# A two-layer trunk on one core: the order in which its SBUF tiles lie

### What does this kernel compute?

```
for l in range(DEPTH):                                   # 2
    h = rms_norm(x, attn_norm_w[l])
    x = x + hybrid_mixer(h, ...)     # one product with w_in (1024 x 2304), attention and short conv, w_out
    h = rms_norm(x, ffn_norm_w[l])
    if l % 2 == 0:
        x = x + swiglu(h, dense_w_gate[0], dense_w_up[0], dense_w_down[0])       # width 3584
    else:
        x = x + moe_swiglu(h, router_w[0], moe_w_gate[0], moe_w_up[0], moe_w_down[0])   # top 2 of 8
return rms_norm(x, final_norm_w)
def swiglu(h, w_gate, w_up, w_down):
    return (jax.nn.silu(h @ w_gate) * (h @ w_up)) @ w_down
```

### Which lines change?

Two blocks of declarations move; no instruction does, and none is added or removed. The mixer's region, and the experts' tiles that share it, come right behind `xT_lo`, ahead of `ident` and all other small tiles. Among the experts' tiles `hT_hi`, `hT_lo`, `xU_hi` and `xU_lo` now come first.

```diff
         xT_hi = sb("xT_hi", [P, K, S], F32R)
         xT_lo = sb("xT_lo", [P, K, S], F32R)
+        mixer_region = ExitStack()
+        proj = sb("proj", [P, T, IN], at=mixer_region)
...
+        mixer_region.close()
+        hT_hi = sb("hT_hi", [P, 4, S], F32R)
+        hT_lo = sb("hT_lo", [P, 4, S], F32R)
+        xU_hi = sb("xU_hi", [P, K, S], F32R)
+        xU_lo = sb("xU_lo", [P, K, S], F32R)
+        silu = sb("silu", [P, 1024])
+        hid = sb("hid", [P, 1024])
+        t_hi = sb("t_hi", [P, T, D], F32R)
+        t_lo = sb("t_lo", [P, T, D], F32R)
+        y_hi = sb("y_hi", [P, D], F32R)
+        y_lo = sb("y_lo", [P, D], F32R)
...
+        pick = sb("pick", [P, T, 2, P], F32R)
+        pickT = sb("pickT", [P, 2, T, P], F32R)
+        x_slots = [(xT_hi, xT_lo), (xU_hi, xU_lo)]
+
         ident = sb("ident", [P, P])
...
-        mixer_region = ExitStack()
...
-        xU_hi = sb("xU_hi", [P, K, S], F32R)
-        xU_lo = sb("xU_lo", [P, K, S], F32R)
-        x_slots = [(xT_hi, xT_lo), (xU_hi, xU_lo)]
```

More of the change, by code:

```diff
@@ L103, in trunk @@
         xT_lo = sb("xT_lo", [P, K, S], F32R)
+        mixer_region = ExitStack()
+        proj = sb("proj", [P, T, IN], at=mixer_region)
+        k_twice = sb("k_twice", [P, T, N_KV, 2, HEAD], at=mixer_region)
+        qT = sb("qT", [P, N_Q // 2, S], at=mixer_region)
+        kT = sb("kT", [P, N_KV, S], at=mixer_region)
+        sc = [sb("sc0", [P, 2, 4, P], at=mixer_region), sb("sc1", [P, 2, 4, 2 * P], at=mixer_region)]
+        pT = sb("pT", [P, 3 * N_Q, P], at=mixer_region)
+        tap1 = sb("tap1", [P, T, CW], at=mixer_region)
+        taps = [tap1[:], qT[:].rearrange("p a s -> p (a s)").rearrange("p (t c) -> p t c", t=T)]
+        conv_row = sb("conv_row", [P, CONV_K, CW], at=mixer_region)
+        squared = sc[1][:].rearrange("p a b c -> p (a b c)").rearrange("p (t d) -> p t d", t=T)
+        pT_two = pT[:, N_Q:3 * N_Q, :].rearrange("p (i x k) q -> p i x (k q)", x=2, k=T)
+        pT_own = pT[:, 0:N_Q, :].rearrange("p (i x) q -> p i x q", x=2)
+        mixer_region.close()
[9 more added lines that the diff above has]
+        y_lo = sb("y_lo", [P, D], F32R)
+        hT_last = [t[:].rearrange("p t d -> p (t d)")[:, 0:4 * S].rearrange("p (j s) -> p j s", j=4)
+                   for t in (t_hi, t_lo)]
+        pick = sb("pick", [P, T, 2, P], F32R)
+        pickT = sb("pickT", [P, 2, T, P], F32R)
+        x_slots = [(xT_hi, xT_lo), (xU_hi, xU_lo)]
         ident = sb("ident", [P, P])
```

### What did one profiled run look like?

The page is one execution under the profiler, slowest core; times in us unless marked ns, Lnnn a source line. Parts: engine busy times, 40 slices in busy tenths (PEclk is TensorE's granted clock), DMA queues, the critical chain, the costliest instruction groups (busy, mean ns, idle before and its releaser), DMA issues.

```text
span 1483.8 us, 18690 instructions
## 1 busy us (share of the span) xinstructions
PE 1437.9 (97%) x6602; PEld 1171.8 (79%) x6604; DVE 1141.7 (77%) x863; ACT 940.0 (63%) x837; POOL 26.4 (2%) x74
## 2 busy tenths in 40 slices
PE   6989999999996999999999999999999999999996
PEld 5768888888875888888888888888888888888885
DVE  4666444445676888998898898889889889888886
ACT  4635343444445777777777777777777777777674
POOL 2001000001001000000000000000000000000000
PEclk9999999999998999999999999999999999999999
DMA  9425655555532899999999999999999999999992
GB/s 327 164 85 172 201 193 181 187 173 182 177 114 72 288 381 366 370 356 375 331 344 362 368 344 356 369 345 344 366 369 356 375 337 346 368 366 353 348 369 91
DMA packets 184838, 429.17 MB, mean 289 GB/s; under 512 B 8096, under 2 KB 10192, under 8 KB 184784
## 3 DMA queue, kind: packets, MB, share of 16 engines
q1 hardware_dynamic: 182736, 425.77, 80.0%
q0 software_dynamic: 576, 2.62, 0.4%
q10 hardware_dynamic: 1472, 0.04, 0.1%
HBM read 427.36 MB, written 1.05 MB: 289 GB/s over the span
## 4 chain that ended last, share of the span: by engine, by line
PE 96%; DVE 2%; ACT 1%; issue 1%; DMA 0%; ACTq 0%; SPq 0%; DVEq 0%; POOL 0%; POOLq 0%
PE ps L1210 30%; PE ps L1212 29%; PE ps L1211 29%; PE ps L1406 2%; PE ps L1303 1%; PE ps L1499 1%; PE ps L1500 1%; DVE xT_lo L823 1%; PE ps L1230 1%; PE ps L1526 0%; PE ps L1527 0%; PE ps L1413 0%; PE ps L1281 0%; PE ps L1292 0%; ACT xT_hi L494 0%
## 5 line engine op out<-in xcount | busy, mean ns | idle before, releaser
L277 DVE TENSOR_TENSOR lo<-raw,hi 128x2048 fp32r<-128x2048 f32 x404 | 920.0, 2290 | 267.0 <-ACT hi L272 266.1
L272 ACT CAST hi<-raw 128x2048 fp32r<-128x2048 f32 x404 | 772.6, 1915 | 319.0 <-PE ps L1212 316.7
L1210 PE MATMUL ps<-hi,xT_hi 128*128 128x512 f32 (+1 forms) x896 | 352.7, 394 | 14.7 <-DVE xT_lo L823 12.6
L1212 PE MATMUL ps<-hi,xT_lo 128*128 128x512 f32 (+1 forms) x896 | 348.4, 389 | 0.0
L1211 PE MATMUL ps<-lo,xT_hi 128*128 128x512 f32 (+1 forms) x896 | 347.9, 388 | 0.0
L1210 PE MATMUL ps<-hi,hT_hi 128*128 128x512 f32 x544 | 215.2, 396 | 1.8 <-DVE hT_lo L1096 1.8
L1211 PE MATMUL ps<-lo,hT_hi 128*128 128x512 f32 x544 | 215.0, 395 | 0.0
L1212 PE MATMUL ps<-hi,hT_lo 128*128 128x512 f32 x544 | 215.0, 395 | 0.0
L1210 PEld LDWEIGHTS ps<-hi,xT_hi 128*128 128x128 f32 x896 | 169.9, 190 | 50.8 <-issue 16.9
L1212 PEld LDWEIGHTS ps<-hi,xT_lo 128*128 128x128 f32 x896 | 169.6, 189 | 35.0
L1211 PEld LDWEIGHTS ps<-lo,xT_hi 128*128 128x128 f32 x896 | 169.9, 190 | 33.0
(11 more groups left out here) (220 smaller groups left out, 746.6 us busy)
## 6 DMA issues: line engine op xcount, KB each, us to landing
raw<-in_moe_w_gate SPq DMA_DIRECT2D x112, 1024.0 KB, 6.6
raw<-in_moe_w_up SPq DMA_DIRECT2D x112, 1024.0 KB, 7.0
raw<-in_moe_w_down SPq DMA_DIRECT2D x112, 1024.0 KB, 6.2
raw<-in_w_in SPq DMA_DIRECT2D x18, 1024.0 KB, 5.6
raw<-in_dense_w_gate SPq DMA_DIRECT2D x14, 1024.0 KB, 5.1
raw<-in_dense_w_up SPq DMA_DIRECT2D x14, 1024.0 KB, 5.0
raw<-in_dense_w_down SPq DMA_DIRECT2D x14, 1024.0 KB, 4.8
raw<-in_w_out SPq DMA_DIRECT2D x8, 1024.0 KB, 5.0
```

The source lines that it names most:

```text
L272: act.copy(hi[s % SPLIT][:], raw[s % RAW][:]).then_inc(s_hi, 1)
L277: dve.tensor_tensor(lo[s % SPLIT][:], raw[s % RAW][:], hi[s % SPLIT][:].bitcast(F32), ALU.subtract).then_inc(s_lo, 1)
L1210: pe.matmul(out_ap, a_hi, b_hi, start=start, stop=False, **kw)
L1212: return pe.matmul(out_ap, a_lo, b_hi, start=False, stop=stop, **kw)
```

### How long did it take before?

| | us |
|---|---|
| median of 3 runs | 1486.64 |
| lowest and highest | 1485.35, 1486.99 |
| the profiled execution | 1485.51 |
| its span, first to last instruction | 1483.8 |

### Faster or slower?

Run time went down by 1.2%.

The changed kernel takes **1468.43 us** (median of 4 runs, 1466.94 to 1469.38), beside 1486.60 for the kernel before in runs next to it (4 runs, 1485.35 to 1486.99): a ratio of **0.9879**, 95% interval 0.9867 to 0.9891. The forecast was 1465.0, in a range from 1461 to 1476. Its profiled execution took 1468.45 us, with a span of 1466.7. The same kernel was run again beside later experiments and took 1466.85 (4 runs, 1466.16 to 1467.13; ratio 0.9869, 0.9852 to 0.9885).

What follows compares the result with a forecast made beforehand. PE's matmul rate was taken to bound the kernel; address gains of 21.5 us by parts took the profiled 1485.5 to 1464.0, 1465.0 for a median, by its terms 1463 to 1467, range 1461 to 1476.

Steps and rivals of the forecast that it cites:

- What bounds the kernel: PE's rate is the time in the experts, two thirds of the span; an address costs 6.67 ns a matmul, 2.9%.
- reading (a): Matmuls run fast where stationary and moving tile start alike modulo 128, however high they lie; the slow ones lose 6.67 ns each.
- Part 1: Moved `hT`, `xU` and `t` start like the weights' tiles: 3,024 matmuls gain 6.67 ns each, 20.2 us.
- Part 2: First `xT` matmuls behind `hT` are still slow, once a step; 34 x 0.033 = 1.1 us, gone when nothing is slow.
- Part 3: Scatter's 64 matmuls gain 0.25 us; transposes 0, at most 3 us if a high `ident` were slow; mixer's fp32 matmuls 0.
- Part 4: DVE and ACT on moved tiles: -4 to +4 ns on some 150 subtractions, off PE's chain, so 0.
- Does the gain arrive?: Check by step lengths: both expert steps become 16.76 us, 21.7 against 21.5 by parts; DVE and DMAs hold, closely.
- rival with a DMA bound near 372 GB/s: Expert steps stop near 16.91 us, losing 8 us of the gain: 1473; DMA or DVE taking back a part, chance 0.05.
- No change: Layout has no effect, or the slow pace goes with `hT` and `xU` wherever they lie: 1486.6 us; chance 0.13.
- Place: Only a tile's height counts, so `hT` and perhaps `xU_hi` gain: 1469.8 or 1475.7 us; chance 0.06.
- Slower: Low border, moving operand too: `hT` and `xU` stay slow, `ident` slows some 460 transposes by 3.1 us, 1489.7; chance 0.04.

### Why was the prediction right, and which step of it missed?

**What bounds the kernel, and reading (a).** The mechanism held: PE's pace was the time, the pace hung on the stationary tile's start against the moving tile's, and with the starts alike `hT` and `xU` took `xT`'s 226.7 ns. Two padded kernels show it from both sides: the old order fast with 192 bytes, the new order slow with 64. One word of it was wrong: "modulo 128". The period is 256. All slow tiles of before were 64 off and no row could part 128 from 256. That this cost nothing is luck of the layout: the region's new start, 147,584, agrees with the moving tiles modulo 256 too. Had it been 128 off, the old order padded by 64 bytes shows what would have come, 1.7 us. And the gather, on which the choice of (a) rested, does not carry it, as the last section shows.

**The size.** By the profiled executions 17.1 us came of 21.5: 2.6 are missing in the experts and 1.8 outside them. By the medians it is 18.2 of 21.6.

**Part 1** said 20.2 us. In the experts, `hT` gained 8.66 of 8.80. `xU` gained 7.57 of 8.96, and the missing 1.4 is 28 steps x 0.05: `xU` now pays a tail behind each turn (0.04) and a disturbance behind `hT` (0.01), which it had no part in as long as it was slow throughout.

**Part 2 is the step that missed.** It had 1.1 us of slow way back from `hT` to `xT` "gone when nothing is slow". Measured, `xT` gained 0.02 us in the experts. By position in a step (mean of 18 plain steps with `xT`): the way back fell from 27 ns to 11, as the first two matmuls behind `hT` are still late, and the tail behind the turn, without its first matmul, grew from 24 to 37. The time from turn to turn gave the same miss a second face: "both are 72 x 0.2267 + 0.44 = 16.76" left both out, 37 + 11 = 48 ns; in the 17.24 of an `xU` step they could not be seen. With them the sum gives 16.81, as measured. 55 steps x 0.048 = 2.6 us is the miss in the experts: the steps were to give 27 x 0.21 + 28 x 0.48 = 19.1 and gave 16.5.

**Part 3.** The scatter gave 0.25 in the experts for a forecast of 0.22, the transposes 0.01, and the mixer's matmuls on `proj` by `pT` take 274 ns as before. **Part 4** held: DVE is busy for 1141.7 us as before, ACT for 940.9 after 940.0, moved tiles among them.

**Does the gain arrive?** It did. PE has no idle time between the first and the last turn of the experts; the 1.9 us before `hT_lo` lie behind the last turn, like the 1.8 of the earlier trace rows. A step took 16.81 us, under the 16.91 at which the rival with a DMA bound near 372 GB/s had it stop, and the DMAs gave 375 over 60 us; so that rival and its 1473 us fell. The Trainium skill's page "SBUF — State Buffer", "A bandwidth-pool intuition that's wrong (but worth ruling out)", has about 358 GB/s between HBM and a core, worked out as a stack's 716 over two cores; here one core was at work, and the trace after the change goes above that, with 361 as the mean of 945 us.

**Outside the experts** the forecast had 2.4 us, and 0.6 came: 1.9 in the dense layer (0.31 a step, for a forecast of 0.35) and 0.1 behind the last turn, less the 1.4 of the two stretches ahead of the dense layer and behind it. The last dense step, with `t` stationary, lies in the latter and gave 0.27 of its 0.3. No step had priced the clock there. Three stretches of the changed kernel's profile, the granted clock third from the end:

```profile
28.00:53.00 25.00, 23.01 (x101) 18.71 (x100) 17.73 (x36) 9.75 (x12) 0.00 (x0) 0.93 0.67 227
438.00:463.00 25.00, 22.72 (x101) 18.58 (x101) 12.63 (x24) 8.07 (x14) 0.00 (x0) 0.93 0.30 88
1440.00:1466.70 26.70, 15.49 (x67) 11.67 (x65) 15.26 (x14) 9.00 (x14) 1.10 (x3) 0.91 0.10 39
```

and of its second profile, the same kernel run again:

```profile
28.00:53.00 25.00, 22.99 (x108) 18.90 (x107) 18.88 (x40) 9.99 (x12) 0.00 (x0) 1.00 0.65 225
438.00:463.00 25.00, 21.25 (x106) 17.42 (x104) 14.24 (x27) 9.54 (x19) 0.08 (x1) 1.00 0.39 127
1440.00:1465.40 25.40, 14.13 (x54) 10.33 (x52) 12.28 (x13) 6.82 (x13) 1.09 (x3) 0.78 0.10 41
```

PE is idle for 2 us of the first two stretches in the first profile, and each holds a spell at the level of 1.2 GHz. PE's timeline there, at 452 us:

```profile
451.79 0.63 PE L1210 MATMUL ps<-hi,xT_lo 128*128 128x512 f32 x1
...
454.35 0.63 PE L1210 MATMUL ps<-hi,xT_lo 128*128 128x512 f32 x1
```

2.56/6 = 0.427 from start to start instead of 0.227, 0.2 us for each matmul. The second profile has idle time in the same places and the full clock, but a spell at 1448. In all, 63 wide matmuls ran at 0.427 in the first, 56 in the second and 56 before: 7 x 0.2 = 1.4 us, and the two spans differ by 1.3. In the second profile 1.9 of the 2.4 us outside the experts came, while the experts' stretch was the same 945.1. So most of this miss is not the layout's. It differs between runs of one kernel, and the terms' range, 1463 to 1467, should have had it.

**Rivals.** *No change* is refuted. It had the Trainium skill's "TensorE: Matmul & The Clock Gate", Part 2, on its side: loading the next weights takes no bandwidth from the running matmul. Then no start of a stationary tile should change the pace; 1500.2 against 1466.3 us for the same instructions does not agree. That it is the weight load which collides with the moving tile is argued from this only; no run took the load away. *Place* fell with the padded old order. *Slower* fell with the transposes: `ident` went low to high and the 220 transposes took 19.46 us for 19.47.

### What carries over to other kernels?

Where PE is the bound, divide start-to-start times of matmuls of one shape by stationary tile; two paces at one clock ask for the addresses, and a tile's start minus its partner's is the thing to compare, not its height. Then try the distance on the chip and don't trust the first period that fits: one pad of 64 bytes would have said "place", one of 192 bytes gave the whole 1.2%. And when a slow stretch is made fast, what it was hiding behind it (here a tail of 0.04 us a step) is paid from then on, so a sum of differences is worth checking against a sum of what is left.

### What did the runs show of the hardware that was not expected?

- A distance of 256 bytes is as good as 0, while 128 costs 5 to 7 ns a matmul and 192 costs 2.
- It is not a price per matmul: with the moving tile of one matmul in three off, all three slow down, to 232.2 on the mean.
- 256 wide matmuls go the other way. With `xT` stationary and 64 off, the kernel with its weights moved has (mean ns of one)

```profile
L1210 PE MATMUL ps<-hi,xT_hi 128*128 128x256 f32 x32 | 9.1, 283 | 0.0
L1211 PE MATMUL ps<-lo,xT_hi 128*128 128x256 f32 x32 | 8.9, 277 | 0.0
```

  where the changed kernel has

```profile
L1208 PE MATMUL ps<-hi,xT_hi 128*128 128x256 f32 x32 | 9.3, 289 | 0.0
L1209 PE MATMUL ps<-lo,xT_hi 128*128 128x256 f32 x32 | 9.0, 283 | 0.0
```

  and 113 ns from start to start where that has 120. PE's timeline of the first, 30 intervals of 3.41 us in all, and of the changed kernel, 36 of 4.31:

```profile
61.37 0.28 PE L1212 MATMUL ps<-hi,xT_lo 128*128 128x256 f32 x1
...
64.78 0.28 PE L1212 MATMUL ps<-hi,xT_lo 128*128 128x256 f32 x1
60.33 0.28 PE L1210 MATMUL ps<-hi,xT_lo 128*128 128x256 f32 x1
...
64.64 0.28 PE L1210 MATMUL ps<-hi,xT_lo 128*128 128x256 f32 x1
```

  The gather was the row on which the choice of (a) rested, as "of the fast kind"; 120 at distance 0 is the slower of the two for this width. The choice came out right on a row that does not carry it.
- Behind four transposes the next six to nine 512 wide matmuls are slow by 1 to 9 ns each, and how long it lasts depends on the start of the transposed tile.
